# Own tokens in blocks of two tiles, with the preceding block's scores and selection parts inside; table conversions reach into two expert units

### What does this kernel compute?

```python
# D = 1024, 4 GLA heads (dk 64, dv 128), 8 PEER heads, 128 keys per half, 16384 experts
mod = silu(c) @ ada_w + ada_b                  # shift, scale, gate for both sub-layers
h = modulate(rmsnorm(x, norm1_g), shift1, scale1)
q, k, v, g, p, a_lr = split(h @ w_in)          # 256, 256, 512, 512, 512, 16 columns
log_a = log_sigmoid(a_lr @ gla_gate_w + gla_gate_b) / 16
o = rmsnorm(gla_chunked(q, k, v, log_a), gla_norm_g) * silu(g)
y = pool over trailing windows 2/4/8/16 of p, minus p, @ pool_w, * pool_scale
x = x + gate1 * (concat([o, y]) @ w_out)
h = modulate(rmsnorm(x, norm2_g), shift2, scale2)
s1, s2 = (h @ w_q) against sub_k1, sub_k2      # 8 heads x 2 x 128 scores a token
idx, gates = top 16 of (top 16 of s1) + (top 16 of s2), softmax
x = x + gate2 * sum over idx of gelu(h . expert_u[idx]) * gates * expert_v[idx]
out = rmsnorm(x, final_g)
```

### What does the change do?

The own stage works in 8 blocks of two tiles. Matmuls with 128-row outputs replace the 64-row ones, and the gate's two products become one projection, with its bias in ScalarE's activation and the cumulative sums as a scan on VectorE. pool_w is multiplied into the projection's pooling columns ahead of the stage, norm gain, pool scale and the gate of the output into w_out. The pooling bands are bf16. The folding of the query weights is in block 0, and inside block b TensorE computes the scores of block b-1, and from block 2 on VectorE runs 16 parts of the selection (5, 5, 3 and 3), for which GpSimd loads scores behind 6 conversions a block. The route stage keeps what is left of the six tiles' selection, with a conversion behind each load up to the 80th. The other 48 conversions are queued in dense units 0 and 1, and each dense load of a table tile waits for that tile's conversion.

```diff
+SEL = (5, 5, 3, 3)
+NCONV = 80
...
+        winb = sf("winb", 8 * WCOLS, BF16)[:].rearrange("p (c n) -> p c n", c=8)
+        woutb = sf("woutb", 8 * D, BF16)[:].rearrange("p (c n) -> p c n", c=8)
...
+        def done_parts(b):
+
+            return sum(SEL) * max(0, b - 1)
+
+        def free_pieces(d):
+
+            n, m = d // (NPART - 1), d % (NPART - 1)
+            return 8 * n + min(8, 2 * m // 5)
...
+                    i = 8
+                    c = 0
+                    for b in range(1, NB):
+                        for _ in range(6):
+                            e.wait_ge(p_D, 8 * (b - 1) + 1)
+                            convert(e, i, i + 1)
+                            i += 1
+                        while c < free_pieces(done_parts(b)) + 2:
+                            e.wait_ge(s_ss[c % 8 // 2], 16 * (c // 8 + 1))
+                            load_scores(e, c // 8, c % 8)
+                            c += 1
+                    pool_done.append((i, c))
 
...
+                    turn(0)
+                    for b in range(NB + 1):
+                        if b < NB:
+                            e.wait_ge(a_T, b + 1)
+                            e.wait_ge(v_T, b + 1)
+                            if b:
+                                e.wait_ge(v_x1, 2 * b - 1)
+                            project2(2, 512, p_zkq)
+                            project2(3, 256, p_zkq)
+                            project2(4, 0, p_zkq)
+                        if b:
+                            e.wait_ge(v_xn2, 2 * b)
+                            e.wait_ge(a_yT, 2 * b)
                             for c in range(8):
-                                mm = e.matmul(bk(4 + q), lhsT=hv[:, c, :], rhs=wqk[:, c, q * 512:(q + 1) * 512], start=(c == 0), stop=(c == 7))
-                            mm.then_inc(p_s, 1)
-
-                    def results(n):
+                                for t in range(2):
+                                    tr = e.transpose(out=bkb(5 if c < 4 else 6)[:, (c % 4) * 256 + t * 128:(c % 4) * 256 + (t + 1) * 128],
+                                                     in_=xn2[:, t * D + c * 128:t * D + (c + 1) * 128], identity=identb[:])
+                            tr.then_inc(p_T2, 1)
+                        if b < NB:
+                            project1(7, 0, 768, p_vgp)
+                            project1(0, 1, 768, p_vgp)
+                            if b == 0:
+                                e.wait_ge(v_k, 1)
+                            project1(1, 0, 1280, p_vgp)
+                            e.wait_ge(a_vgp, 6 * b + 1)
+                            project1(7, 1, 1280, p_vgp)
+                            e.wait_ge(a_vgp, 6 * b + 2)
+                            project1(0, 0, 1792, p_vgp)
+                            e.wait_ge(a_vgp, 6 * b + 3)
+                            project1(1, 1, 1792, p_vgp)
+                        if b:
+                            e.wait_ge(a_T2, b)
+                            e.wait_ge(v_T2, b)
+                        if b < NB:
+                            heads(b)
+                        if b:
+                            for q in range(4):
+                                scores(b - 1, 0, q)
+                        else:
+                            for g in range(8):
+                                fold(g)
+                        if b < NB:
+                            outputs(b, 0)
+                            update(b, 0)
+                            pool(b, 0)
+                            pool(b, 1)
+                        if b:
+                            scores(b - 1, 1, 0)
+                            scores(b - 1, 1, 1)
+                        else:
+                            for g in range(8, 12):
+                                fold(g)
+                        if b < NB:
+                            outputs(b, 1)
+                            update(b, 1)
+                        if b:
+                            scores(b - 1, 1, 2)
+                        else:
+                            fold(12)
+                            fold(13)
+                        if b < NB:
+                            turn_y(b, 0)
+                        if b:
+                            scores(b - 1, 1, 3)
+                        else:
+                            fold(14)
+                            fold(15)
+                        if b < NB:
+                            mix(b, 0, 0)
+                            turn_y(b, 1)
+                            mix(b, 0, 1)
+                            if b + 1 < NB:
+                                turn(b + 1)
+                            mix(b, 1, 0)
+                            mix(b, 1, 1)
...
+                    def select(b, count):
+                        if b >= 2:
+                            for _ in range(count):
+                                n, m = done[0] // (NPART - 1), done[0] % (NPART - 1)
+                                route(e, rt, n, m)
+                                done[0] += 1
...
+                            select(b, SEL[0])
+                            heads(b)
+                            if b == 0:
+                                for g in range(8):
+                                    fold(g)
+                            select(b, SEL[1])
+                            update(b, 0)
+                            gated(b, 0)
+                            if b == 0:
+                                for g in range(8, 12):
+                                    fold(g)
+                            select(b, SEL[2])
+                            update(b, 1)
+                            gated(b, 1)
+                            if b == 0:
+                                for g in range(12, 16):
+                                    fold(g)
+                            select(b, SEL[3])
+                            residual(b, 0)
+                            if b + 1 < NB:
+                                evac_T(b + 1)
+                            center2(b, 0)
+                            residual(b, 1)
+                            center2(b, 1)
...
+                    i = i0
+                    for c in range(c0, 8 * NR0):
+                        load_scores(e, c // 8, c % 8)
+                        if i < NCONV:
+                            convert(e, i, i + 1)
+                            i += 1
...
+                    me.n, me.at = n0, at0
+                    for n in range(d0 // (NPART - 1)):
+                        route(e, me, n, NPART - 1)
+                    for d in range(d0, NR0 * (NPART - 1)):
+                        n, m = d // (NPART - 1), d % (NPART - 1)
+                        route(e, me, n, m)
+                        if m == NPART - 2:
...
                         if c >= NUB:
                             e.wait_ge(p_sc, c - NUB + 1)
+                        if c < NE:
+                            e.wait_ge(s_cu[c % 4], 16 * (c // 4 + 1))
                         e.dma_start(out=ut[c % NUB][:], in_=UTs[(c // HB % 2) * HB + c % HB]).then_inc(s_ut[c % NUB], 16)
...
                         u, m = c // HB, c % HB
+                        if c < NE:
+                            e.wait_ge(s_cv[c % 4], 16 * (c // 4 + 1))
                         e.dma_start(out=vt[c % NVB][:], in_=Vbs[m // 32, (u % 2) * 32 + m % 32]).then_inc(s_vt[c % NVB], 16)
...
-                    for i in range(4):
-                        e.wait_ge(s_cu[i], 16 * NE // 4)
-                        e.wait_ge(s_cv[i], 16 * NE // 4)
...
+                            if u == 0 and b % 2:
+                                convert(e, NCONV + b // 2, NCONV + b // 2 + 1)
+                            if u == 1 and NCONV + 24 + b < NE:
+                                convert(e, NCONV + 24 + b, NCONV + 24 + b + 1)
...
+                        if u == 0:
+                            convert(e, NCONV + 16, NCONV + 24)
...
```

More of the change, by code:

```diff
@@ L301, in _ @@
                             load_x(n + NX)
+                    for g in range(4):
+                        load_ada(48 + g)
+                    e.dma_start(out=pwst[:].rearrange("p (g d) -> p g d", g=4), in_=pool_w.rearrange("g c d -> c g d")).then_inc(s_c, 16)
                 @block.gpsimd
@@ L383, in _ @@
                             complete(n)
[L385 to L389, removed]
                     e.wait_ge(a_S, 2)
@@ L842, in phase_own @@
+                    for o in range(2):
+                        rows = slice(o * 64, (o + 1) * 64)
+                        op = e.tensor_copy(out=state[rows, :].rearrange("p (r v) -> p r v", r=2), in_=bk(6)[rows, :].rearrange("p (r v) -> p r v", r=2)[:, :, o * 128:(o + 1) * 128])
+                    op.then_inc(v_st, 1)
             ps.close()
@@ new lines, in sem @@
+                return st.enter_context(nc.semaphore("o_" + n))
+            wqk = ta("wqk", 8 * 2048, BF16)
+            wqkv = wqk[:].rearrange("p (c n) -> p c n", c=8)
+            wqs = [ta("wqs%d" % i, D, BF16) for i in range(3)]
```

(141 more changed lines are left out.)

852 lines of the change are left out of this document (482 added, 370 removed).

### Where does the old version spend its time?

One profiled execution on the slowest core, in us unless ns is written; L12 is line 12 of the kernel. 1 busy time (PEld: TensorE's weight loads), 2 busy tenths in 40 slices (PEclk: granted clock), 3 DMA queues, 4 the chain that ended last, 5 costly groups with the idle time before them and its releaser, 6 DMA issues.

```text
span 3737.5 us, 58766 instructions; the slowest of 8 cores (3713.9 to 3737.5 us)
## 1 busy us (share of the span) xinstructions
PE 2783.8 (74%) x17482; PEld 1441.8 (39%) x17482; DVE 1939.1 (52%) x6109; ACT 1087.8 (29%) x2219; POOL 367.0 (10%) x757
## 2 busy tenths in 40 slices
PE   4976454545454458003999999999999999999995
PEld 2544232323232334003444444444444444444442
DVE  4533222221212127889777778877788755363112
ACT  2742223222222223003332323423324243142220
POOL 0000111111000010002100011101011100010001
PEclk9988676767676769555999999999999999999997
DMA  9893999999200055001445565555555544555444
GB/s 256 214 207 60 120 129 121 129 122 129 47 15 29 9 116 196 23 20 46 143 144 154 147 169 154 169 157 149 157 163 170 171 138 139 161 169 163 153 142 127
DMA packets 218295, 488.22 MB, mean 131 GB/s; under 512 B 45026, under 2 KB 46452, under 8 KB 211716
## 3 DMA queue, kind: packets, MB, share of 16 engines
q1 hardware_dynamic: 192116, 368.94, 33.1%
q0 software_dynamic: 25872, 115.54, 21.3%
HBM read 523.85 MB, written 105.38 MB: 168 GB/s over the span
## 4 chain that ended last, share of the span: by engine, by line
PE 43%; DVE 5%; issue 3%; DMA 2%; ACT 1%; DVEq 0%; POOL 0%; SPq 0%; POOLq 0%; ACTq 0%
PE ps L1282 23%; PE ps L1295 17%; PE ps L1264 4%; DMA sq<-scs 1%; DVE d_ohA L1419 1%; DVE cmpb L933 0%; DVE d_acc L1426 0%; DVE cmpb L915 0%; DVE cmpb L923 0%; DMA d_grow<-g2s 0%; DMA d_x1h<-x1s 0%; DVE d_ohA L1416 0%; DVE vv L870 0%; DVE idx L874 0%; DVE idx L882 0%
## 5 line engine op out<-in xcount | busy, mean ns | idle before, releaser
L1282 PE MATMUL ps<-d_h2tt,d_ut 128*128 128x512 bf16 x4096 | 977.1, 382 | 4.4 <-ACT d_gl L1380 3.4
L1295 PE MATMUL ps<-d_vt,d_g 128*128 128x512 bf16 x4096 | 966.5, 379 | 3.6 <-DMA d_vt<-Vbs 3.5
L1282 PEld LDWEIGHTS ps<-d_h2tt,d_ut 128*128 128x128 bf16 x4096 | 402.1, 98 | 492.1 <-issue 18.5
L1380 ACT ACTIVATE d_gl<-ps 128x512 bf16<-128x512 f32 x512 | 305.8, 597 | 927.9 <-PE ps L1282 924.0
L1295 PEld LDWEIGHTS ps<-d_vt,d_g 128*128 128x128 bf16 x4096 | 370.7, 98 | 385.9 <-issue 6.0
L1461 DVE TENSOR_TENSOR d_g<-d_gl,d_g 128x512 bf16<-128x512 bf16 x512 | 219.6, 429 | 487.6 <-ACT d_gl L1380 480.3
L1417 DVE TENSOR_TENSOR d_ohB<-iotab,d_rep 128x2048 bf16<-128x2048 bf16 x256 | 316.4, 1236 | 0.0
L1336 ACT CAST d_g<-ps 128x512 bf16<-128x512 f32 x512 | 294.2, 581 | 59.9 <-PE ps L1264 59.9
L1264 PE MATMUL ps<-d_ohA,d_ohB 128*128 128x64 bf16 x4096 | 211.1, 199 | 75.3 <-DVE d_ohA L1419 73.3
L1264 PEld LDWEIGHTS ps<-d_ohA,d_ohB 128*128 128x128 bf16 x4096 | 193.7, 102 | 186.6 <-issue 86.9
L1499 POOL COPY d_rep<-ring 128x192 bf16<-128x192 bf16 x256 | 112.8, 453 | 761.8 <-DVE d_ohA L1419 729.1
(11 more groups left out here) (228 smaller groups left out, 3124.3 us busy)
## 6 DMA issues: line engine op xcount, KB each, us to landing
d_ut<-UTs SPq DMA_DIRECT2D x512, 256.0 KB, 2.6
d_vt<-Vbs SPq DMA_DIRECT2D x512, 256.0 KB, 2.9
UTs<-put POOLq DMA_DIRECT2D x128, 256.0 KB, 17.3
Vbs<-pv POOLq DMA_DIRECT2D x128, 256.0 KB, 19.5
f_adt<-adaT SPq DMA_DIRECT2D x48, 512.0 KB, 9.7
f_xt<-x_pre SPq DMA_DIRECT2D x48, 512.0 KB, 9.0
scs<-r_ssb SPq DMA_DIRECT2D x16, 1024.0 KB, 4.8
sq<-scs POOLq DMA_DIRECT2D x128, 128.0 KB, 3.4
```

The costliest lines, as they stand in the source:

```text
L1282: mm = e.matmul(bk(sbank(u, i)), lhsT=uv[:, c8, :], rhs=h2v[:, c8, :], start=(c8 == 0), stop=(c8 == 7))
L1295: mm = e.matmul(bk(b0 + j), lhsT=act[:, i, j * 128:(j + 1) * 128], rhs=vv[:, i % 2, :], start=(i == 0), stop=(i == HB - 1))
L1380: e.activation(out=gl[i % 2][:], in_=bk(sbank(u, i)), func=AF.Gelu).then_inc(a_gelu, 1)
```

### How fast was the old version?

| | |
|---|---|
| time, median of 3 runs (lowest, highest) | 3761.99 us (3744.34, 3920.43) |
| profiled execution, its own time | 3739.19 us |
| span of its slowest core | 3737.5 us |
| busy over the span: PE, DVE, ACT, POOL | 74%, 52%, 29%, 10% |
| chain that ended last, by engine | PE 43%, DVE 5%, issue 3%, DMA 2% |
| first PE work of the own stage (L670) | at 348.49 us |
| last PE work of the own stage (L728) | at 1325.82 us |
| first load of scores for the selection (L849) | at 1385.4 us |
| granted TensorE clock, mean over the core | 0.859 |

### What was expected?

Blocks were bound by TensorE's 42 us plus waits, 62 us each. Prefix 345, blocks 496, fill, last scores and folding 25, selection 185 put dense near 1050; 2040 plus 10 gave 3100, predicted as 3095 us, range 3010 to 3190.

### What happened to the run time?

The edit saved 12.1% of the run time.

| | before | after |
|---|---|---|
| time, median of all executions (lowest, highest) | 3753.16 us (3730.7, 3920.43) | 3410.78 us (3285.11, 3556.05) |
| profiled execution | 3739.19 us | 3299.83 us |
| span of its slowest core | 3737.5 us | 3298.1 us |

The ratio is 0.879, 95% interval 0.8691 to 0.8889.

What follows compares the result with a forecast made beforehand.

Steps and rivals of the forecast that it cites:

- forecast sum of 3100: Whole kernel: prefix 345, blocks 496, fill, last scores and folding 25, remaining selection 185, dense 2040 plus 10 us.
- A block of two tiles: Own stage: each of eight blocks takes 62 us, with TensorE at 42 us and the rest for waits.
- 42 us of TensorE's work: Own stage: TensorE's work in a block of two tiles, projections, mix and preceding scores included, 42 us.
- price of 1.73 us for eight scores matmuls: Own stage: eight scores matmuls of 512 columns take 1.73 us at full clock.
- The allowance for waits: Own stage: a block takes 62 us, for waits that stay and score loads queued behind six conversions.
- the 496 forecast for its blocks: Own stage: eight blocks of 62 us make 496 us.
- The remaining selection: After the own stage: the selection parts left, with conversions between their loads, take 185 us.
- a term of its own: Around the blocks: fill, last scores and folding together take 25 us.
- The count of parts: Selection after the own stage: 138 parts are left, at some 1.25 us a part.
- The dense stage: Dense stage: keeps its 2040 us, plus 10 us for conversions nearly filling the queues in units 0 and 1.
- The other side: Conversions double two dense units (+500 us), selection waits every block (+25 us each), to 3800 us; slower by over 2%: 0.02.
- Selection inside the blocks: Own stage: a block's 16 selection parts take VectorE 20 us, beside about 20 us of block work, in 62 us.

### Why was the prediction wrong in size, and right in direction?

**Main cause of the measured outcome.** The kernel gained because two tiles now share one shorter chain, and the scores run in its gaps. From the first own transposes to the dense stage's first matmuls it is 826 us instead of 1349, on the slowest cores. The chain is the larger part: the own stage took 573 us instead of 977. A block without conversion traffic and with one of eight scores matmuls took 50 us, where two single tiles took 122. The traffic doesn't explain that: the single tiles' pace rose by only 7% when the conversions were over (618 matmuls in 200 us with them, 1324 in 400 us after). How much is the pairing and how much the shorter chain, no run separates. The two windows of the kernel before, with the DMA share, last but one, falling from 1.01 to 0.17:

```profile
500.00:700.00 200.00, 95.97 (x618) 60.69 (x619) 42.52 (x117) 53.00 (x119) 37.56 (x78) 0.69 1.01 125
900.00:1300.00 400.00, 198.74 (x1324) 123.86 (x1324) 84.76 (x232) 101.07 (x228) 6.75 (x14) 0.70 0.17 35
```

The whole scores matmuls added 3 us (445 us for the stage against 442); before, folding and scores stood by themselves after the own stage, with the first of the selection, from about 1336 to 1500 us. The 96 of 234 selection parts that moved into the blocks gave little: 12 us on the slowest cores, 35 us by the medians of the eight.

The forecast of 3095 us (3010 to 3190) against 3285 and 3300 measured failed on one thing: what the table conversions cost the transfers around them. Of the 198 us between the forecast sum of 3100 and the profiled span of 3298, 120 lie in the own stage and the selection after it (826 against a forecast of 706), 70 in the dense stage (2120 against 2050) and 7 ahead of both. With the conversions' traffic taken out, and everything else left, the kernel took 3040 us, the own stage with the selection after it 652 us and the dense stage 2029.

Part of it is that the slowest core counts. With conversions running the cores drifted apart: own stage and selection took 753 to 826 us within one execution, median 793, and the dense stage 2079 to 2120, median 2097. Without the traffic the eight cores lay within 650 to 654 and 2023 to 2030. The forecast had no term for this. Why some cores lose more stays open.

**A block of two tiles: 62 us, measured 71.6 (573 / 8, the first one's filling included).** The forecast took 42 us of TensorE's work and 20 for waits. The work was right: with neither conversions' traffic nor selection a block took 44.5 us, TensorE busy for 98% of it. (Its price of 1.73 us for eight scores matmuls was read from dense ones of the same shape; 32 scores matmuls took 7.08 us in the changed kernel.) The allowance for waits was not: VectorE waited 115 us in the own stage for scores that it had to read back, as each block queues its loads behind six conversions; TensorE then stood for up to 28 us and came back at the lower clock. ScalarE waited 59.5 us more for score stores. Without the traffic the stage took 445 us instead of 573, under the 496 forecast for its blocks.

**The remaining selection: 185 us, measured 253.** The 253 hold the last block's scores too, some 20 us, for which the forecast had a term of its own (25 us, with the filling and the folding). The count of parts was right; a load behind each conversion was underpriced. Without the traffic it took 207 us. Of those, some 24 are VectorE's wait for ScalarE's exponentials of the first two tiles, which sit behind the last scores in ScalarE's order; the forecast had no term for them.

**The dense stage: 10 us more, measured 81 more (2039 to 2120).** In proportion this was the worst step. It added mean DMA shares: 0.53 for the stage and 120 of 250 us for the conversions, 1.01 in all, called that nearly full, and priced it at 10 us. Neither half held. The measured shares were 0.62 in the stage's first 267 us and 0.80 in the next 265, well short of full, and the loss came all the same, most of it in the second stretch: 1181 matmuls in 265 us, where the stage without conversions does 1619 in 250. A mean share says little here, as the conversions come in bursts, nine in a row at the end of unit 0, and the tile buffers are four and five deep. The chain that ended last runs through loads of table tiles in units 0 and 1 that took 11 to 36 us, against a median of 2.8 and 3.0 us from issue to landing over the kernel (start, us, what):

```profile
1331.20 11.32 DMA d_ut<-UTs
...
1436.22 36.05 DMA d_vt<-Vbs
...
1550.94 24.54 DMA d_ut<-UTs
...
1640.82 26.53 DMA d_ut<-UTs
```

TensorE itself waited 11 times for the first table in that stretch, up to 8.9 us each, 53.9 us in all. The loads did not stand for want of their own tile's conversion: SyncE never paused at that wait. With all conversions ahead of the dense stage it took 2030 us again, at the price of 239 us in which nothing else ran. So reaching into the dense stage is right, at 90 us on the slowest core (67 by the medians, 2097 against 2030) and not at 10.

**The other side.** The sentence on how the change might lose named this mechanism (dense loads starved, selection behind conversions, +25 us a block) and priced it at +500 and +200 us. Its kind was right and the time lay between, at 3285 and 3300 of 3100 and 3800; it should have moved the likeliest time, not only the tail.

**Queue order against bandwidth.** With the loads queued ahead of the conversions and all bytes kept, the kernel took 3200 to 3226 us: 59 us less in the own stage and 29 less in the selection after it (56 and 12 by the medians of the cores). The rest did not go away, as ScalarE then waited for the tiles of tokens (68.9 us in four waits), whose loads landed in 22.0 us instead of 4.3. Transfers by SyncE and by GpSimd are hit alike: a score store by SyncE landed in 11.4 us among conversions and in 2.5 us without, a score load by GpSimd in 12.0 and 3.4. The Trainium skill, "DMA: Bandwidth & Descriptors", section "Issuing engines are not separate DMA queues", says that transfers started by the scalar, sync or gpsimd engine run on the same 16 DMA engines and interleave. The trace agrees, by those four numbers.

**Selection inside the blocks.** It was counted as hidden work. With the conversions' traffic it saved 12 us on the slowest cores (826 us from the first transposes to the dense stage with it, 838 without) and 35 by the medians (793 and 828), and without the traffic 73 us. The parts lengthened the own stage by 39 us where their scores came at once (406 to 445), and by 79 where they came late (494 to 573).

### What carries over to other kernels?

Price a background stream by what it does to the landing time of each transfer that somebody waits for, not by adding DMA shares: a transfer on the critical chain that takes 3 us alone took 12 us here with up to four conversions outstanding, and each such load sits in an engine that others wait for. Queue the short awaited loads first. Don't trust a mean share well below one where the buffers are only a few transfers deep: the dense stage lost most of its 90 us in a stretch with a measured share of 0.80. A steadier pace with fewer conversions outstanding would be the next thing to try; no run here shows it. Look at all cores, as a load that comes and goes makes them drift apart, and the slowest one counts. When work is folded into another stage's gaps, check whether its inputs arrive there; the same arithmetic cost 39 us in the gaps with its inputs at hand and 79 us without.

### What did the runs show of the hardware?

- A gap in TensorE costs twice. After 28 us idle, eight matmuls of 512 columns took 3.57 us instead of 1.89, and over the own stage the clock was 0.81 with the conversions and 0.90 without. Taking seven of eight scores matmuls out (in the kernel without conversion traffic) lowered the clock of the blocks from 0.96 to 0.80 and shortened the stage by 3 us only.
- Conversions from DRAM to DRAM with a change of type take 5 us for their two transfers of 256 KB written each, at a DMA share of 0.96 and 110 GB/s (239 us for 48). The dense stage's plain loads move 151 GB/s at a share of 0.53. The 110 count the bytes written; the float32 source is twice that.
- Bursts of conversions make the cores of one execution differ: 753 to 826 us for the own stage and the selection after it with them, 650 to 654 without.
